# Ten fp32 weight pieces become split pieces, eighteen low parts come from ScalarE and an accumulating DMA, and 16 convolution taps change place

## The chip, the cores and the metric

The kernel runs on one core of a Trainium2 chip. The metric is the device time of one execution in microseconds. TensorE (PE) multiplies, VectorE (DVE), ScalarE (ACT) and GpSimd (POOL) do the rest, and SyncE (SP) only issues DMAs. GpSimd issues DMAs too, on a queue of its own. All engines run their own instruction list in order and meet at semaphores.

## The reference, cut to what matters

Two transformer blocks follow each other on 256 rows of 1024 columns. What the change touches is the first block: the normalized rows are projected by one weight matrix of 1024 x 5192, the result is cut into pieces, and from these come an index score with a top-64 choice, an attention over the chosen keys, and a causal depthwise convolution with 31 taps.

```python
h = modulate(rmsnorm(x, norm_mix_g[l]), sh_m, sc_m)
proj = h @ w_in[l]
q, k, v, qi, ki, wi, u, ga, gb = jnp.split(proj, split_at, axis=-1)
y_attn = dsa_attention(q, k, v, qi, ki, wi) @ w_attn_proj[l]
y_conv = conformer_conv(u, w_dw[l], b_dw[l], conv_ln_g[l], conv_ln_b[l]) @ w_conv_proj[l]
...
idx_logits = jnp.einsum('btjd,bsd->btjs', qib, k_idx32) * (IDX_DIM ** -0.5)
score = jnp.einsum('btj,btjs->bts', wb, jax.nn.relu(idx_logits))
_, sel = lax.top_k(score, topk)
```

All inputs and outputs are fp32.

## The kernel before

**Pieces.** Every weight is streamed in blocks of 1 MB into one of four raw buffers, and a block is two pieces of 128 x 1024 fp32, numbered 0 to 276 through the whole kernel. A piece serves two k-tiles and two row tiles, so four products of 128x128 by 128x512. An ordinary piece is split: ACT rounds it to fp32r into w_hi (`conv` in the ACT block, L1243), DVE subtracts to get the low part into w_lo (`conv` in the DVE block, L1712), and PE runs three fp32r matmuls for each product (`mm3`: high by high L569, high by low L570, low by high L571). w_hi and w_lo have four slots each (`RING`); ACT may fill a slot once PE has counted the piece four earlier in `piece_used`, DVE waits for `hi_ready`, PE for `lo_ready`, and SP loads a raw buffer again once the low part of its last piece is made.

**Native pieces.** Pieces 25 to 34 are not split: `native(p)` makes ACT and DVE skip them, and PE multiplies plain fp32 straight from the raw buffer (L602), with SP waiting for `piece_used` to load that buffer again.

**The stretch around the change** is the first block's projection and attention. For s = 3, 4, 5 and k = 0 to 3, PE runs piece 4s+1+k and then a few small products: the index logits (L737; the third of a group waits for ACT's relu of the first), turns of columns (L648), column sums (L723). ACT, at the same (s, k), first converts piece 4s+5+k, four ahead of PE, and then does the relus (L1364) or copies. DVE converts the same piece, then takes products of the modulation weights for s = 3 (L1788), index scores (L1915), and for s = 4 and 5 the rounds of the top-64 choice (`top_rounds`: max8 L1944, match-and-replace L1947) with convolution taps (L1926, L1930) between them. There are 124 taps (31 for each of four column groups), counted on by `conv_taps`.

Then comes the attention loop of 16 steps. DVE: a bias tile (L2029), the masked maximum (L2051), taps by `A1_TAPS[n]`, then the low part of piece 29+(n-1) and on. ACT: the exponential of step n+1 (L1331), the conversion of piece 29+n (two pieces, 29 and 30, at n = 1), the copy of the turned probabilities of step n (L1417). PE: the turn of step n (L810, waits for the exponential of n and for the copy of n-1), at even n the scores for n+2 and n+3 (L800), piece 26+n, the values of n-1 (L817). So native pieces 25 and 26 stand ahead of the loop and 27 to 34 in steps 1 to 8. After the loop the outputs are scaled (L2078), turned, and piece 41 begins.

**GpSimd's queue.** `ada_block(n)` loads 1 MB of modulation weights. Blocks 14 and 15 wait for DVE's products in s = 2, block 16 for those in s = 3, block 17 for `piece_used` of piece 34, since its buffer lies on the fp32 features that native pieces read. The late products of DVE in steps 11 on use blocks 16 and 17.

## Time and profile before

| | us |
|---|---|
| median of three runs | 949.65 |
| lowest, highest | 948.02, 950.03 |
| the profiled execution's own time | 949.03 |
| its span | 947.2 |
| TensorE busy in the span | 908.8 |
| VectorE busy | 627.1 |
| ScalarE busy | 457.7 |

The span is the profiled execution from its first to its last instruction; 1.8 us of its own time lie around it. Busy time is a share over stages with different limits, so the rows further down go by stretches. In timelines a row is start, duration, engine, line, operation, tiles and count; rows of one engine overlap a little, so the cost of an operation in a chain is the distance from its start to the next start.

### The profile page before, as it was taken

How to read it: one execution, taken by the hardware profiler on the slowest of the kernel's cores; microseconds unless marked ns; L12 is line 12 of the kernel's file. 1: busy time of each engine (PE TensorE's matmuls, PEld its weight loads, DVE VectorE, ACT ScalarE, POOL GpSimd, SP SyncE). 2: the span in 40 equal slices, each digit the busy share in tenths (PEclk: the TensorE clock that was granted, in tenths of full speed). 3: DMA queues.
4: the chain of work that ended last, by engine and by line, in shares of the span. 5: the costliest groups of instructions: out<-in, count | busy, mean ns of one | idle time of the engine just before them, and what ended most of it. 6: DMA issues, size and time to landing. Idle time of an engine off the chain costs nothing.

```text
span 947.2 us, 11986 instructions
## 1 busy us (share of the span) xinstructions
PE 908.8 (96%) x4235; PEld 730.6 (77%) x4235; DVE 627.1 (66%) x1022; ACT 457.7 (48%) x711; POOL 31.7 (3%) x42
## 2 busy tenths in 40 slices
PE   3999999899999999999999999999999999999997
PEld 3877754678788888887888777788888788888785
DVE  3897999988755555676757545788645665555444
ACT  0554523365554444543754555574535565555432
POOL 2110000010000000000000000000000000000000
PEclk9999999999999999999999999999999999999999
DMA  9999324566485555475555343455552376554531
GB/s 333 349 387 345 125 89 149 200 235 202 151 265 182 177 178 185 181 268 208 171 185 180 131 148 119 134 188 190 178 178 59 122 228 190 189 188 178 178 134 44
DMA packets 103030, 178.10 MB, mean 188 GB/s; under 512 B 6318, under 2 KB 52635, under 8 KB 102986
## 3 DMA queue, kind: packets, MB, share of 16 engines
q1 hardware_dynamic: 96138, 151.23, 47.7%
q0 software_dynamic: 6848, 26.28, 7.4%
q8 instruction: 27, 0.44, 0.2%
q14 instruction: 17, 0.14, 0.0%
HBM read 176.39 MB, written 1.05 MB: 187 GB/s over the span
## 4 chain that ended last, share of the span: by engine, by line
PE 72%; DVE 13%; issue 8%; DMA 4%; ACT 2%; SPq 0%; POOL 0%; DVEq 0%; POOLq 0%; ACTq 0%
PE bank L569 18%; PE bank L571 17%; PE bank L570 17%; PE bank L983 10%; DVE conv_out L1930 5%; DVE w_lo L1712 2%; ACT w_hi L1243 1%; DVE ada_acc L1788 1%; DMA raw_weights<-in_w_in 1%; DMA tap_rows<-in_w_dw 1%; PE bank L962 1%; PE bank L648 1%; DMA ada_raw<-in_w_ada 1%; PE bank L640 1%; PE bank L1186 1%
## 5 line engine op out<-in xcount | busy, mean ns | idle before, releaser
L1712 DVE TENSOR_TENSOR w_lo<-raw_weights,w_hi 128x1024 fp32r<-128x1024 f32 x267 | 324.2, 1222 | 225.7 <-ACT w_hi L1243 224.5
L1243 ACT ACTIVATE w_hi<-raw_weights 128x1024 fp32r<-128x1024 f32 x267 | 280.5, 1057 | 283.0 <-PE bank L571 200.5
L569 PE MATMUL bank<-w_hi,a_hi 128*128 128x512 f32 x808 | 323.4, 400 | 3.2 <-issue 1.3
L571 PE MATMUL bank<-w_hi,a_lo 128*128 128x512 f32 x808 | 315.9, 391 | 0.0
L570 PE MATMUL bank<-w_lo,a_hi 128*128 128x512 f32 x808 | 315.4, 390 | 0.0
L569 PEld LDWEIGHTS bank<-w_hi,a_hi 128*128 128x128 f32 x808 | 152.2, 188 | 38.8 <-issue 6.5
L571 PEld LDWEIGHTS bank<-w_hi,a_lo 128*128 128x128 f32 x808 | 152.0, 188 | 32.7
L570 PEld LDWEIGHTS bank<-w_lo,a_hi 128*128 128x128 f32 x808 | 152.4, 189 | 29.7 <-issue 0.2
L983 PE MATMUL bank<-w_hi,ff_hi 128*128 128x512 f32 x176 | 55.1, 394 | 0.8 <-DVE hidden_rows L2210 0.5
L983 PE MATMUL bank<-w_lo,ff_hi 128*128 128x512 f32 x176 | 54.3, 390 | 0.0
L983 PE MATMUL bank<-w_hi,ff_lo 128*128 128x512 f32 x176 | 54.2, 389 | 0.0
L1930 DVE SCALAR_TENSOR_TENSOR conv_out<-conv_in,conv_taps_T,conv_out 128x256 f32<-128x256 f32 x120 | 51.2, 481 | 0.0
L1331 ACT ACTIVATE probabilities<-masked_scores,row_stats 128x128 f32<-128x128 f32 (+1 forms) x32 | 14.5, 455 | 59.8 <-DVE row_stats L2051 43.7
L983 PEld LDWEIGHTS bank<-w_hi,ff_hi 128*128 128x128 f32 x176 | 32.7, 188 | 8.6 <-DVE hidden_rows L2210 0.9
L983 PEld LDWEIGHTS bank<-w_hi,ff_lo 128*128 128x128 f32 x176 | 33.0, 188 | 7.0
L983 PEld LDWEIGHTS bank<-w_lo,ff_hi 128*128 128x128 f32 x176 | 33.0, 188 | 6.9
L602 PE MATMUL bank<-raw_weights,feature_rows_early 128*128 128x512 f32 x80 | 36.5, 601 | 0.1
L602 PEld LDWEIGHTS bank<-raw_weights,feature_rows_early 128*128 128x128 f32 x80 | 14.5, 190 | 16.3 <-issue 16.0
L1788 DVE SCALAR_TENSOR_TENSOR ada_acc<-ada_start,row_stats,ada_acc 128x512 f32<-128x512 f32 x35 | 26.3, 750 | 1.0
L569 PE MATMUL bank<-w_hi,mem_hi 128*128 128x512 f32 x64 | 25.8, 403 | 0.0
L571 PE MATMUL bank<-w_hi,mem_lo 128*128 128x512 f32 x64 | 25.0, 391 | 0.0
L570 PE MATMUL bank<-w_lo,mem_hi 128*128 128x512 f32 x64 | 24.9, 390 | 0.0
(264 smaller groups left out, 846.0 us busy)
## 6 DMA issues: line engine op xcount, KB each, us to landing
raw_weights<-in_w_in SPq DMA_DIRECT2D x40, 1024.0 KB, 5.0
raw_weights<-in_w_ffn_in SPq DMA_DIRECT2D x44, 512.0 KB, 4.5
raw_weights<-in_w_gate_up SPq DMA_DIRECT2D x44, 512.0 KB, 4.5
ada_start<-in_w_ada POOLq DMA_DIRECT2D x11, 1024.0 KB, 11.1
raw_weights<-in_w_ffn_out SPq DMA_DIRECT2D x9, 1024.0 KB, 4.8
raw_weights<-in_w_down SPq DMA_DIRECT2D x9, 1024.0 KB, 4.8
ada_raw<-in_w_ada POOLq DMA_DIRECT2D x8, 1024.0 KB, 8.3
raw_weights<-in_w_out SPq DMA_DIRECT2D x8, 1024.0 KB, 5.0
```

Of the source, the lines that this page charges most:

```text
L569: pe.matmul(ps, hi[:, kt, ts], wh, start=start, stop=False)
L570: pe.matmul(ps, hi[:, kt, ts], wl, start=False, stop=False)
L571: return pe.matmul(ps, lo[:, kt, ts], wh, start=False, stop=stop)
L602: last = pe.matmul(ps, f_h1[:, kt, t * P:(t + 1) * P], w, start=(kt == 0), stop=(kt == 2 * n - 1))
L640: pe.matmul(bank[b][:, 0:SEQ], ident, const[:, 0:SEQ], start=True, stop=True)
L648: last = pe.transpose(bank[b0 + g][:, kk * SEQ + t * P:kk * SEQ + (t + 1) * P], src[:, t, c:c + P], ident)
L983: o = pe.matmul(bank[out_bank(t, c)][:], lhs[:, kt, ts], w[:, c * W:(c + 1) * W], start=(kt == 0 and n == 0), stop=(kt == KF - 1 and n == 2))
L1243: act.activation(w_hi[:, slot, 0:m], raw[:, b % RAW, half * PIECE:half * PIECE + m], ACT.Copy)\
L1331: act.activation(p_work[:, n % 2, 0, 0:keys], s_work[:, n % 2, 0, 0:keys], ACT.Exp, scale=-1.0, bias=stat[:, 32 + n % 2:33 + n % 2], accum ...
L1712: dve.tensor_tensor(w_lo[:, slot, 0:m], raw[:, b % RAW, half * PIECE:half * PIECE + m], w_hi[:, slot, 0:m], ALU.subtract).then_inc(lo_read ...
L1788: o = dve.scalar_tensor_tensor(out=slot, in0=w, scalar=c, in1=slot, op0=ALU.mult, op1=ALU.add)
L1930: dve.scalar_tensor_tensor(out=conv_out[:, g, :], in0=conv_in[:, g, k:k + SEQ], scalar=taps[:, g, k:k + 1], in1=conv_out[:, g, :], op0=ALU ...
```

## The change

Pieces 17 to 34 (`ADDED`) get their low part in a new way, and no piece is native any more. For such a piece ACT writes two tiles from the raw buffer: first the negated rounding into w_lo, then the rounding into w_hi. GpSimd waits for the first and issues a DMA that reads the same 512 KB of w_in from device memory again and adds it onto w_lo (L542 of the changed kernel). DVE skips the piece. PE waits for the high part and for that DMA. A piece's slot is its number modulo 4 for all pieces. SP loads a raw buffer again once ACT, and for ordinary pieces DVE, have read it. The 18 DMAs stand on GpSimd's queue behind modulation block 15 and ahead of block 16, and block 17 no longer waits for PE.

For ACT this is 28 more instructions of 128x1024 (18 negations, and high parts of ten pieces that were native). For DVE it is eight subtractions fewer (pieces 17 to 24). PE runs 120 fp32r matmuls in place of 40 plain ones. Of the 124 taps, 16 move from the attention loop to the rounds of the top-64 choice: one more in each of 16 rounds, and the loop has 7 a step in place of 9, ending one step later.

```diff
-NATIVE_FIRST, NATIVE_LAST = 25, 34
+ADDED = tuple(range(17, 35))
...
-A1_TAPS = (1,) + (9,) * 10 + (7,)
+A1_TAPS = (1,) + (7,) * 11 + (4,)
...
                 q = last_piece_of(b - RAW)
-                if native(q):
-                    sp.wait_ge(piece_used, q + 1)
-                else:
-                    sp.wait_ge(lo_ready, split_count(q) + 1 + i * step)
+                if added(q):
+                    sp.wait_ge(hi_ready, q + 1)
+                if not added(q) or not added(q - 1):
+                    sp.wait_ge(lo_ready, residue_count(q) + (not added(q)) + i * step)
...
-            if n == 17:
-                pool.wait_ge(piece_used, NATIVE_LAST + 1)
...
-        for n in range(14, 20):
+        for n in range(14, 16):
+            ada_block(n)
+        for p in ADDED:
+            s, j = (p - P_IN1) // 4, (p - P_IN1) % 4
+            pool.wait_ge(sem["negated"], added_count(p) + 1)
+            pool.dma_start(w_lo[:, p % RING, :].rearrange("p (k n) -> p k n", k=2),
+                           w2["w_in"].rearrange("(k p) n -> p k n", p=P)[:, 2 * j:2 * j + 2, IN1_COLS[s]:IN1_COLS[s] + W],
+                           accum_op=ALU.add).then_inc(added_landed[p % RING], 16)
+        for n in range(16, 20):
             ada_block(n)
...
-            if native(p):
-                b, half = block_of(p)
-                pe.wait_ge(raw_landed[b % RAW], 16 * (b // RAW + 1))
+            if added(p):
+                pe.wait_ge(hi_ready, p + 1)
+                pe.wait_ge(added_landed[p % RING], 16 * (1 + sum(q < p and q % RING == p % RING for q in ADDED)))
...
-                    if native(p):
-                        w = raw[:, b % RAW, half * PIECE + kk * W:half * PIECE + (kk + 1) * W]
-                        last = pe.matmul(ps, f_h1[:, kt, t * P:(t + 1) * P], w, start=(kt == 0), stop=(kt == 2 * n - 1))
-                    else:
-                        last = mm3(ps, kbase + kt, t, hi, lo, wh[:, kk, :], wl[:, kk, :], kt == 0, kt == 2 * n - 1)
+                    last = mm3(ps, kbase + kt, t, hi, lo, wh[:, kk, :], wl[:, kk, :], kt == 0, kt == 2 * n - 1)
...
+                if added(q):
+                    act.activation(w_lo[:, slot, :], raw[:, b % RAW, half * PIECE:(half + 1) * PIECE], ACT.Copy, scale=-1.0)\
+                        .then_inc(sem["negated"], 1)
...
-                    top_rounds(0, range(0, 1), 2)
+                    top_rounds(0, range(0, 1), 3)
...
-                    top_rounds(1, range(0, 2), 1)
+                    top_rounds(1, range(0, 2), 2)
```

**ScalarE, s = 3, k = 2 to s = 4, k = 0.** The relus are those of the index logits. Before:

```order
31 L1243 ACTIVATE w_hi<-raw_weights 128x1024
32 L1364 ACTIVATE relu_tile<-bank 128x128 x3
33 L1243 ACTIVATE w_hi<-raw_weights 128x1024
34 L1364 ACTIVATE relu_tile<-bank 128x128 x2
35 L1320 ACTIVATE z_projected<-bank 128x512 x2
36 L1243 ACTIVATE w_hi<-raw_weights 128x1024
37 L1364 ACTIVATE relu_tile<-bank 128x256 x3
```

After, in the same place:

```order
33 L1244 ACTIVATE w_lo<-raw_weights 128x1024
34 L1247 ACTIVATE w_hi<-raw_weights 128x1024
35 L1368 ACTIVATE relu_tile<-bank 128x128 x3
36 L1244 ACTIVATE w_lo<-raw_weights 128x1024
37 L1247 ACTIVATE w_hi<-raw_weights 128x1024
38 L1368 ACTIVATE relu_tile<-bank 128x128 x2
39 L1324 ACTIVATE z_projected<-bank 128x512 x2
40 L1244 ACTIVATE w_lo<-raw_weights 128x1024
41 L1247 ACTIVATE w_hi<-raw_weights 128x1024
42 L1368 ACTIVATE relu_tile<-bank 128x256 x3
```

Each group of relus now stands behind two conversions in place of one.

**ScalarE, steps 0 to 2 of the attention loop.** L1331 (L1335 after) is the exponential, L1417 (L1421) the copy of the turned probabilities. Before:

```order
49 L1331 ACTIVATE probabilities,row_stats<-masked_scores,row_stats 128x128 x2
50 L1417 ACTIVATE probabilities_T<-bank 128x128
51 L1331 ACTIVATE probabilities,row_stats<-masked_scores,row_stats 128x256
52 L1417 ACTIVATE probabilities_T<-bank 128x128
53 L1331 ACTIVATE probabilities,row_stats<-masked_scores,row_stats 128x256
54 L1417 ACTIVATE probabilities_T<-bank 128x256
```

After:

```order
65 L1335 ACTIVATE probabilities,row_stats<-masked_scores,row_stats 128x128 x2
66 L1421 ACTIVATE probabilities_T<-bank 128x128
67 L1335 ACTIVATE probabilities,row_stats<-masked_scores,row_stats 128x256
68 L1244 ACTIVATE w_lo<-raw_weights 128x1024
69 L1247 ACTIVATE w_hi<-raw_weights 128x1024
70 L1244 ACTIVATE w_lo<-raw_weights 128x1024
71 L1247 ACTIVATE w_hi<-raw_weights 128x1024
72 L1421 ACTIVATE probabilities_T<-bank 128x128
73 L1335 ACTIVATE probabilities,row_stats<-masked_scores,row_stats 128x256
74 L1244 ACTIVATE w_lo<-raw_weights 128x1024
75 L1247 ACTIVATE w_hi<-raw_weights 128x1024
76 L1421 ACTIVATE probabilities_T<-bank 128x256
```

Between an exponential and the copy that follows it there was nothing in steps 1 to 5; now there are four conversions in step 1 and two in each later one.

**VectorE, s = 4, k = 1**, two rounds of the top-64 choice. Before, and then after:

```order
91 L1712 TENSOR_TENSOR w_lo<-raw_weights,w_hi 128x1024
92 L1915 SCALAR_TENSOR_TENSOR score<-relu_tile,index_weights,score 128x256 x2
93 L1944 MAX top_81<-score 128x8
94 L1930 SCALAR_TENSOR_TENSOR conv_out<-conv_in,conv_taps_T,conv_out 128x256
95 L1947 MATCH_REPLACE score<-top_81,score 128x128
96 L1930 SCALAR_TENSOR_TENSOR conv_out<-conv_in,conv_taps_T,conv_out 128x256
97 L1944 MAX top_81<-score 128x8
```

```order
84 L1919 SCALAR_TENSOR_TENSOR score<-relu_tile,index_weights,score 128x256 x3
85 L1948 MAX top_81<-score 128x8
86 L1934 SCALAR_TENSOR_TENSOR conv_out<-conv_in,conv_taps_T,conv_out 128x256
87 L1951 MATCH_REPLACE score<-top_81,score 128x128
88 L1934 SCALAR_TENSOR_TENSOR conv_out<-conv_in,conv_taps_T,conv_out 128x256 x2
89 L1948 MAX top_81<-score 128x8
```

The subtraction is gone, and each round has one tap more.

## Rows read from the trace of the kernel before

**Rows 1.** The page: busy time by engine, and the chain's lines.

```profile
PE 908.8 (96%) x4235; PEld 730.6 (77%) x4235; DVE 627.1 (66%) x1022; ACT 457.7 (48%) x711; POOL 31.7 (3%) x42
...
PE bank L569 18%; PE bank L571 17%; PE bank L570 17%; PE bank L983 10%; DVE conv_out L1930 5%; DVE w_lo L1712 2%; ACT w_hi L1243 1%; DVE ada_acc L1788 1%; DMA raw_weights<-in_w_in 1%; DMA tap_rows<-in_w_dw 1%; PE bank L962 1%; PE bank L648 1%; DMA ada_raw<-in_w_ada 1%; PE bank L640 1%; PE bank L1186 1%
```

**Rows 2.** Windows of 10 us: stretch, length, busy by engine, PEclk, DMA share, GB/s.

```profile
100.00:110.00 10.00, 10.00 (x51) 6.99 (x50) 9.65 (x28) 5.07 (x10) 0.00 (x0) 1.00 0.32 105
...
150.00:160.00 10.00, 10.00 (x34) 4.96 (x33) 10.00 (x31) 2.69 (x9) 0.00 (x0) 1.00 0.33 107
...
170.00:180.00 10.00, 7.70 (x33) 6.00 (x32) 10.00 (x26) 2.55 (x7) 0.75 (x1) 0.84 0.86 313
```

**Rows 3.** Timeline of VectorE, from the index scores to the scaled outputs.

```profile
101.80 1.23 DVE L1712 TENSOR_TENSOR w_lo<-raw_weights,w_hi 128x1024 fp32r<-128x1024 f32 x1
102.94 0.48 DVE L1915 SCALAR_TENSOR_TENSOR score<-relu_tile,index_weights,constants 128x256 f32<-128x256 f32 x1
...
131.99 0.29 DVE L2029 SCALAR_TENSOR_TENSOR bias_tile<-constants,score 128x128 f32<-128x128 f32 x1
...
134.42 3.25 DVE L1930 SCALAR_TENSOR_TENSOR conv_out<-conv_in,conv_taps_T,conv_out 128x256 f32<-128x256 f32 x8
137.59 0.41 DVE L2051 CUSTOM_DVE_ANT_0 masked_scores<-bank,bias_tile 128x256 f32<-128x256 f32 x1
...
141.83 0.41 DVE L2051 CUSTOM_DVE_ANT_0 masked_scores<-bank,bias_tile 128x256 f32<-128x256 f32 x1
...
145.94 0.28 DVE L2051 CUSTOM_DVE_ANT_0 masked_scores<-bank,bias_tile 128x128 f32<-128x128 f32 x1
...
200.17 1.29 DVE L2078 TENSOR_TENSOR z_projected<-bank,row_stats 128x512 f32<-128x512 f32 x2
```

**Rows 4.** Timeline of ScalarE, s = 3 and 4, and step 7.

```profile
92.54 1.06 ACT L1243 ACTIVATE w_hi<-raw_weights 128x1024 fp32r<-128x1024 f32 x1 [0.47 <-PE bank L571]
93.50 0.43 ACT L1364 ACTIVATE relu_tile<-bank 128x128 f32<-128x128 f32 x2
...
101.67 0.64 ACT L1364 ACTIVATE relu_tile<-bank 128x256 f32<-128x256 f32 x2
...
138.05 0.51 ACT L1331 ACTIVATE probabilities<-masked_scores,row_stats 128x256 f32<-128x256 f32 x1 [3.58 <-DVE row_stats L2051]
...
138.56 0.26 ACT L1417 ACTIVATE probabilities_T<-bank 128x128 f32<-128x128 f32 x1
```

**Rows 5.** Timeline of TensorE: two logit groups, then pieces 22 to 26.

```profile
89.00 0.49 PE L737 MATMUL bank<-kiT,qiT 64*128 64x128 f32 x2 [0.36 <-ACT relu_tile L1364]
...
93.82 0.48 PE L737 MATMUL bank<-kiT,qiT 64*128 64x128 f32 x2 [0.95 <-ACT relu_tile L1364]
...
118.02 0.48 PE L569 MATMUL bank<-w_hi,a_hi 128*128 128x512 f32 x1
...
126.39 0.49 PE L800 MATMUL bank<-kT,qT 64*128 64x128 f32 x4
126.81 7.13 PE L602 MATMUL bank<-raw_weights,feature_rows_early 128*128 128x512 f32 x16
133.78 0.27 PE L810 MATMUL bank<-constants,probabilities 128*128 128x128 f32 x1
```

**Rows 6.** Timeline of TensorE: step 10, one piece behind a wait.

```profile
176.19 0.41 PE L810 MATMUL bank<-constants,probabilities 128*128 128x128 f32 x2 [2.25 <-ACT probabilities_T L1417]
...
176.95 0.79 PE L569 MATMUL bank<-w_hi,a_hi 128*128 128x512 f32 x1
...
181.36 0.33 PE L817 MATMUL bank<-z_projected,probabilities_T 128*128 128x64 f32 x2
```

**Rows 7.** Windows of 1 us, columns as in rows 2.

```profile
173.00:174.00 1.00, 0.95 (x6) 0.68 (x4) 1.00 (x2) 0.00 (x0) 0.00 (x0) 1.00 1.03 403
...
178.00:179.00 1.00, 1.00 (x4) 0.81 (x3) 1.00 (x2) 0.00 (x0) 0.00 (x0) 0.50 1.03 385
```

**Rows 8.** DMA issues from 60 to 215 us: KB each, median us to landing.

```profile
raw_weights<-in_w_in SPq DMA_DIRECT2D x12, 1024.0 KB, 5.0
ada_late<-in_w_ada POOLq DMA_DIRECT2D x4, 1024.0 KB, 8.2
ada_start<-in_w_ada POOLq DMA_DIRECT2D x4, 1024.0 KB, 5.9
...
gate_ffn_rows<-in_b_ada POOLq DMA_DIRECT2D x1, 512.0 KB, 6.8
```

More of the change, by code:

```diff
@@ L111, in last_piece_of, with added, added_count, residue_count @@
     return 2 * b + (b < 2)
-def native(p):
-    return NATIVE_FIRST <= p <= NATIVE_LAST
-def split_count(p):
-    return p - min(max(p - NATIVE_FIRST, 0), NATIVE_LAST + 1 - NATIVE_FIRST)
-def slot_freed(p):
-    return max(q for q in range(p) if not native(q) and split_count(q) == split_count(p) - RING) + 1
+def added(p):
+    return p in ADDED
+def added_count(p):
+    return sum(q < p for q in ADDED)
+def residue_count(p):
+    return p - added_count(p)
 N_H1, N_H2, N_FINAL1, N_M2, N_CR, N_F2, N_FINAL2 = range(7)
@@ L268, in build @@
     second_landed = [S(f"second_half_landed{i}") for i in range(RAW)]
+    added_landed = [S(f"added{i}_landed") for i in range(RING)]
     hi_ready, lo_ready, piece_used = S("hi_ready"), S("lo_ready"), S("piece_used")
@@ L1705, in conv @@
             for q in range(p, p + n):
[L1706 removed]
+                if added(q):
                     continue
                 b, half = block_of(q)
[L1709 to L1710 removed]
+                slot = q % RING
+                dve.wait_ge(hi_ready, q + 1 + i * 8)
                 m = KD * SMALL if q == P_SMALL else PIECE
```

39 lines of the change are left out of this document (17 added, 22 removed).

## Prediction

> **What bounds the kernel now.** I read the page first. TensorE is busy 96% of the span and the chain that ended last is mostly its matmul lines, but 5% of that chain is VectorE's convolution line L1930 and 2% its subtraction L1712 [rows 1]. That is about 45 us in which TensorE does not lead. The windows say where: from 100 to 180 us VectorE is busy 9.65 us or more of every ten, while TensorE, also full at first sight, drops to 7.7 of ten at 170 to 180 [rows 2]. The VectorE timeline settles it: from the first 256-wide index score at 102.94 to the bias tile at 131.99, and on to the scaled outputs at 200.17, it has hardly a gap, and every step of the attention loop shows ScalarE waiting 3.5 us for VectorE's maximum [rows 3, 4]. So this stretch, from 103 to 200 us, ends when VectorE's list ends; what TensorE saves in it is worth nothing by itself, and what leaves VectorE's list in it is worth its full time, unless something new comes late. Before 103 us TensorE leads (its only waits there are those for relus), and after 200 us it leads again.
>
> **TensorE, pieces 25 to 34.** Two native pieces ran from 126.81 to 133.78, 3.49 us each. Three split pieces ran from 118.02 to 126.39, 2.79 us each [rows 5]. The change is worth 10 x 0.70 = 7.0 us of TensorE's time. The cover is VectorE's list, so I price this at 0. It matters because a loop step of VectorE becomes shorter too, and TensorE has to keep up: a step on TensorE is a split piece of 2.79 us plus 0.5 to 0.7 us of turns, scores and values.
>
> **VectorE, subtractions.** One costs 101.80 to 102.94 = 1.14 us [rows 3]. Eight go. Five of them (pieces 17 to 21) stand ahead of 102.94, where VectorE does not lead: nothing, apart from the last one, which is in the next term. Three (22 to 24) stand in the full stretch: **-3.4 us**.
>
> **VectorE, taps.** Eight taps take 134.42 to 137.59, 0.39 us each [rows 3]. Sixteen of them move: +6.3 us before 131.99 and -6.3 us behind it. Both places are on the same full list, so this is 0 in the sum, but the loop begins later and its steps are shorter. Steps 2 and 3 now start 4.24 and 4.11 us apart (137.59, 141.83, 145.94) [rows 3]; two taps fewer make it 3.3 to 3.45 us.
>
> **ScalarE, 18 negations.** A conversion costs 92.54 to 93.50 = 0.96 us [rows 4]; a negation has the same shape and I take the same. ScalarE has room for 28 of them (27 us, with 5.07 and 2.69 us busy of ten, rows 2), but they stand in front of work that others wait for. In s = 3 the third index logit of a group waits for a relu that stands behind the conversion: TensorE waited 0.36 us at 89.00 and 0.95 us at 93.82 [rows 5]. Each wait grows by one negation, so TensorE reaches piece 17 about 1.9 us later. The relu that opens the 256-wide scores (101.67, done about 102.0) then stands behind one more negation: 102.0 + 1.9 + 1.0 = 104.9, in place of VectorE's start at 102.94, since the subtraction that filled the time until then is gone. **+1.9 us**, on the path. Two further groups (s = 4, k = 0 and 1) delay TensorE by another 1.9 us, which its shorter pieces absorb: it would end pieces 25 and 26 at 126.8 + 3.8 + 2 x 2.79 = 136.2, and VectorE's first bias tile stands at 131.99 + 1.9 - 3.4 + 6.3 = 136.8.
>
> **ScalarE in the loop.** In step 1 the copy that TensorE's next turn needs stands behind four conversions, 3.9 us, where there was nothing (138.05, then 138.56, rows 4). TensorE will stand still some 4 to 4.5 us ahead of the turn of step 2, once. VectorE does not wait for that: its maximum of step 4 needs scores that come right behind this turn, 0.7 to 1 us ahead of time by these numbers. But the clock may answer. Behind a standstill of 2.25 us the granted clock was 0.50, the lower of the two levels (1.2 GHz), and the piece took 176.95 to 181.36 = 4.41 us in place of 2.79 [rows 6, 7]. The same here costs 1.6 us, less the slack of 0.7 to 1: 0 to 0.9 us on VectorE's list. I take **+0.7 us**, near the upper end, because the standstill is longer than the one in the row.
>
> **GpSimd and the accumulating DMA.** No row has such a DMA. Nearest are 1 MB loads on the same queue, 5.9 and 8.2 us to landing (the latter beside other loads), and 6.8 us for 512 KB issued right behind one of 1 MB [rows 8]. A lower bound is half of the quiet load, 3 us; if reading both sides doubles the work of 512 KB to that of 1 MB, it is 5.9 to 8.2. I take 7 us, and keep 3 to 14 (twice the row beside other traffic, less the part that isn't data) for the range. What it may last: in the loop a slot goes round through one negation (0.96), the DMA, the piece on TensorE (2.79) and some 0.2 us of signals, in four steps. A step is therefore at least (L + 3.9)/4, which is 2.7 us at 7 us and 3.35 us at 9.5. Up to about **9.5 us** VectorE's step covers it: 0. The rate is near a limit too: 1 MB raw plus 2 x 512 KB added for two steps of 3.35 us is 313 GB/s of 403 seen [rows 7]; if the added bytes count twice it is 470, which does not fit, and the raw buffers, filled up to eight pieces ahead, cover only a part of it.
>
> The Trainium skill, DMA: Bandwidth & Descriptors, section Anatomy of one DMA, fits a GpSimd DMA as 2.0 us plus bytes over 436 GB/s. By that an estimate for 512 KB is 3.2 us, and 4.4 with both sides read; the row of 1 MB has 5.9 against 4.4 by the fit, so the trace is above it and I don't lean on it. By the fit the DMA would be covered with 5 us to spare and the sum would stay as it is.
>
> Behind the 18 issues stands modulation block 16, issued at 91.66 us before and some 60 us later now; it is used from 182.6 us on, and block 17 (170.8 before) comes earlier. Nothing. SP's raw loads are released earlier, at ScalarE's read. Nothing.
>
> **The sum:** -3.4 + 1.9 + 0.7 = -0.8 us. From the profiled execution's own 949.03 that gives 948.2. That execution was 0.6 us below the median of the three runs (949.65), so against the median I say **948.8 us**.
>
> **Rivals.** (1) *The low parts come late*, the case on the other side. It decides at about 9.5 us from issue to landing. Above it the pieces from 25 to 34 are paced by the ring: at 12 us a step is 3.98 us in place of 3.35, 0.63 x 8 = 5.0 us, to 953.8; at 10.5 us it is 2 us, to 950.9; at 14 us some 9. For it: an accumulating DMA must read its target too, 18 of them double the traffic, and 8.2 us was seen for 1 MB beside other loads. Against: 512 KB is half of that, and DMA is a third busy here [rows 2]. 0.22.
> (2) *ScalarE's queue does not delay the index logits*, or only once, for instance because relus find their logits late anyway. Then the whole -3.4 stays, with at most 0.4 from a subtraction that stood on the path at 101.80: 945.5 to 946.5. For it: ScalarE is idle half the time. Against: TensorE's 0.95 us at 93.82 is released by exactly that relu. 0.17.
> (3) *TensorE falls behind*: standstills ahead of the loop and in step 1 both drop the clock, and with 3.3 us of own work in a 3.35 us step nothing is caught up. Two dips of 1.6 us less one slack of 0.8: +2.4 in place of +0.7, so 950.5 to 952. For it: the row at 176 us. Against: ahead of the loop the standstill is under 2 us by my numbers. 0.11.
> (4) The forecast, 0.50, with an own range of 947.3 to 950.2: the three terms with the clock term between 0 and 0.9, and half a microsecond for hand-overs on either side.
>
> **How the numbers follow.** About 0.2%, 1.9 us, is what a measurement of this kernel can tell from no change. The forecast's case puts 0.10 below 947.75, 0.38 within, 0.02 above. Case 2 is faster (0.17). Case 1 gives 0.19 slower, 0.03 within. Case 3 gives 0.09 slower, 0.02 within. That is 0.27 faster, 0.43 within, 0.30 slower. The range of 946.4 to 953.5 leaves out half of case 2 and the upper half of case 1, some 0.19.
>
> **What would show it.** Right: VectorE has no gap of note from its first 256-wide index score (near 105) to the scaled outputs (near 199.3), its first bias tile stands near 136.8, loop steps are 3.3 to 3.45 us until step 6, the third logits of s = 3 wait 1.3 and 1.9 us for a relu, and TensorE stands still over 4 us ahead of the turn of step 2. Wrong: pieces (L569) that wait for a DMA onto w_lo, or a landing time above 9.5 us (rival 1); index scores that begin at 103 (rival 2); VectorE's maximum waiting for scores in steps 4, 6 and 8 with a granted clock of 0.50 just ahead (rival 3). A change of the span behind 205 us would be outside all of them.

## The result, and the profile after

The changed kernel's first four times have a median of 956.73 us (955.1 to 957.45), beside 948.89 us of the kernel before: a ratio of 1.0071, 95% interval 1.0057 to 1.0085. It is slower, where 0.8 us less was forecast, and it lies outside the range. Six more times of the same kernel (`after_again`) have a median of 955.23, a ratio of 1.0065 [1.0041, 1.0090]; over all ten it is 956.4, and that is meant below by "the changed kernel's" time. The kernel before was measured 89 times beside the experiments, with a median of 950.2. So the loss is 6 to 8 us.

The page of the profiled execution (957.45 us), busy time by engine and the first lines of the chain. They answer to [rows 1].

```profile
PE 908.5 (95%) x4275; PEld 742.8 (78%) x4275; DVE 618.1 (65%) x1014; ACT 484.1 (51%) x739; POOL 52.9 (6%) x60
...
PE 77%; issue 8%; DVE 7%; DMA 4%; ACT 3%; SPq 1%; POOL 0%; DVEq 0%; POOLq 0%; ACTq 0%
```

TensorE is as busy as before (908.8), although its pieces are shorter. The windows of 10 us say why; they answer to [rows 2], with the same columns.

```profile
100.00:110.00 10.00, 9.19 (x43) 6.57 (x43) 2.63 (x8) 6.25 (x11) 2.35 (x2) 0.94 0.85 196
150.00:160.00 10.00, 9.37 (x38) 7.42 (x38) 8.83 (x26) 6.98 (x15) 3.01 (x3) 0.71 1.06 223
170.00:180.00 10.00, 9.82 (x50) 7.73 (x49) 9.81 (x24) 4.40 (x10) 0.00 (x0) 1.00 1.08 309
```

From 100 to 110 us VectorE is busy 2.63 us in place of 9.65. From 150 to 160 the granted clock is 0.71, where it was 1.00, and the DMA engines are busy 1.06 in place of 0.33, three times as much, while the rate doubled (223 for 107 GB/s). VectorE's timeline (start, duration, engine, line, operation, tiles, count, idle time before and its releaser) answers to [rows 3]:

```profile
105.00 0.81 DVE L1919 SCALAR_TENSOR_TENSOR score<-relu_tile,index_weights,score 128x128 f32<-128x128 f32 x2 [4.47 <-ACT relu_tile L1368]
108.49 0.48 DVE L1919 SCALAR_TENSOR_TENSOR score<-relu_tile,index_weights,constants 128x256 f32<-128x256 f32 x1 [2.69 <-ACT relu_tile L1368]
...
140.66 0.29 DVE L2033 SCALAR_TENSOR_TENSOR bias_tile<-constants,score 128x128 f32<-128x128 f32 x1
...
161.03 0.42 DVE L2055 CUSTOM_DVE_ANT_0 masked_scores<-bank,bias_tile 128x256 f32<-128x256 f32 x1 [2.20 <-PE bank L803]
...
169.60 1.23 DVE L1716 TENSOR_TENSOR w_lo<-raw_weights,w_hi 128x1024 fp32r<-128x1024 f32 x1 [1.71 <-ACT w_hi L1247]
...
206.14 1.29 DVE L2082 TENSOR_TENSOR z_projected<-bank,row_stats 128x512 f32<-128x512 f32 x2
```

VectorE's list, which by the prediction paces this stretch, has gaps now, in which it waits for other engines. ScalarE's timeline, beside [rows 4], shows two kinds of new instructions ahead of what others wait for: two conversions ahead of relus, and four ahead of a copy.

```profile
95.42 1.06 ACT L1244 ACTIVATE w_lo<-raw_weights 128x1024 fp32r<-128x1024 f32 x1 [2.73 <-PE bank L578]
96.38 1.04 ACT L1247 ACTIVATE w_hi<-raw_weights 128x1024 fp32r<-128x1024 f32 x1
97.33 0.42 ACT L1368 ACTIVATE relu_tile<-bank 128x128 f32<-128x128 f32 x2
...
146.44 1.04 ACT L1244 ACTIVATE w_lo<-raw_weights 128x1024 fp32r<-128x1024 f32 x1
147.39 1.04 ACT L1247 ACTIVATE w_hi<-raw_weights 128x1024 fp32r<-128x1024 f32 x1
148.34 1.04 ACT L1244 ACTIVATE w_lo<-raw_weights 128x1024 fp32r<-128x1024 f32 x1
149.28 1.04 ACT L1247 ACTIVATE w_hi<-raw_weights 128x1024 fp32r<-128x1024 f32 x1
150.23 0.26 ACT L1421 ACTIVATE probabilities_T<-bank 128x128 f32<-128x128 f32 x1
```

And TensorE's timeline, beside [rows 5] and [rows 6]:

```profile
91.89 0.49 PE L740 MATMUL bank<-kiT,qiT 64*128 64x128 f32 x2 [1.11 <-ACT relu_tile L1368]
...
97.64 0.73 PE L740 MATMUL bank<-kiT,qiT 64*128 64x128 f32 x2 [1.89 <-ACT relu_tile L1368]
98.30 0.79 PE L576 MATMUL bank<-w_hi,a_hi 128*128 128x512 f32 x1
...
102.57 0.49 PE L740 MATMUL bank<-kiT,qiT 64*128 64x128 f32 x4
...
140.11 0.47 PE L576 MATMUL bank<-w_hi,a_hi 128*128 128x512 f32 x1 [1.70 <-DMA w_lo<-in_w_in]
...
150.63 0.66 PE L813 MATMUL bank<-constants,probabilities 128*128 128x128 f32 x2 [3.58 <-ACT probabilities_T L1421]
...
151.95 0.79 PE L576 MATMUL bank<-w_hi,a_hi 128*128 128x512 f32 x1
...
156.56 0.33 PE L820 MATMUL bank<-z_projected,probabilities_T 128*128 128x64 f32 x2
```

Piece 16 took 98.30 to 102.57 = 4.27 us behind a wait of 1.89, and piece 28 took 4.61 us behind one of 3.58; in [rows 5] a split piece takes 2.79. Both ran for most of their length at the lower clock (0.50, 1.2 GHz). TensorE waited three times for a low part, 3.4 us in all. In the second profile (after_again) the turn of step 2 waited 1.99 us and not 3.58, and a low part was waited for 2.08 us ahead of it. The DMA issues from 60 to 215 us, beside [rows 8]:

```profile
raw_weights<-in_w_in SPq DMA_DIRECT2D x13, 1024.0 KB, 9.1
w_lo<-in_w_in POOLq DMA_DIRECT2D x18, 512.0 KB, 9.5
```

**Where the 8.5 us of span went**, in five stages between the same instructions of both kernels. Their ends are the column sums of s = 3 (L723, L726 after), the first 256-wide index score, the first bias tile, the scaled outputs, and the end.

| stage, us | before | the sum said | after | after again |
|---|---|---|---|---|
| A start to column sums | 87.27 | 87.3 | 89.41 | 86.91 |
| B to the 256-wide scores | 15.67 | 17.6 | 19.08 | 17.51 |
| C to the bias tile | 29.05 | 31.9 | 32.17 | 33.73 |
| D to the scaled outputs | 68.18 | 62.6 | 65.48 | 64.72 |
| E to the end | 747.03 | 747.0 | 749.56 | 749.53 |
| span | 947.2 | 946.4 | 955.7 | 952.4 |

Of the 9.3 us between the sum and the first profile, 1.7 lie in B and C together, 2.9 in D, and 4.7 in A and E, where the change touches no instruction of TensorE, VectorE or ScalarE.

### The profile page after: what moved, and what is told of

Read it like the earlier page. It is cut to its first block, busy times and chain, and to the rows that moved or that the text cites. A ratio compares the mean times of both kernels' runs of the same rounds, so it can differ in the third digit from the quotient of the medians.

```text
span 955.7 us, 12126 instructions
## 1 busy us (share of the span) xinstructions
PE 908.5 (95%) x4275; PEld 742.8 (78%) x4275; DVE 618.1 (65%) x1014; ACT 484.1 (51%) x739; POOL 52.9 (6%) x60
## 4 chain that ended last, share of the span: by engine, by line
PE 77%; issue 8%; DVE 7%; DMA 4%; ACT 3%; SPq 1%; POOL 0%; DVEq 0%; POOLq 0%; ACTq 0%
PE bank L576 19%; PE bank L578 19%; PE bank L577 19%; PE bank L986 10%; DVE conv_out L1934 2%; ACT w_hi L1247 2%; DMA tap_rows<-in_w_dw 1%; DMA w_lo<-in_w_in 1%; DVE w_lo L1716 1%; PE bank L965 1%; DMA ada_raw<-in_w_ada 1%; PE bank L651 1%; DVE ada_acc L1792 1%; PE bank L643 1%; PE bank L1189 1%
## 5 line engine op out<-in xcount | busy, mean ns | idle before, releaser
L1716 DVE TENSOR_TENSOR w_lo<-raw_weights,w_hi 128x1024 fp32r<-128x1024 f32 x259 | 314.5, 1222 | 222.7 <-ACT w_hi L1247 221.5
L1247 ACT ACTIVATE w_hi<-raw_weights 128x1024 fp32r<-128x1024 f32 x277 | 290.9, 1056 | 274.5 <-PE bank L578 198.9
L576 PE MATMUL bank<-w_hi,a_hi 128*128 128x512 f32 x848 | 341.5, 403 | 6.7 <-DMA w_lo<-in_w_in 3.4
L578 PE MATMUL bank<-w_hi,a_lo 128*128 128x512 f32 x848 | 332.8, 392 | 0.0
L577 PE MATMUL bank<-w_lo,a_hi 128*128 128x512 f32 x848 | 332.2, 392 | 0.0
L576 PEld LDWEIGHTS bank<-w_hi,a_hi 128*128 128x128 f32 x848 | 160.7, 189 | 45.9 <-issue 12.5
L578 PEld LDWEIGHTS bank<-w_hi,a_lo 128*128 128x128 f32 x848 | 160.3, 189 | 34.8
L577 PEld LDWEIGHTS bank<-w_lo,a_hi 128*128 128x128 f32 x848 | 160.7, 189 | 31.2 <-issue 0.2
L1335 ACT ACTIVATE probabilities<-masked_scores,row_stats 128x128 f32<-128x128 f32 (+1 forms) x32 | 14.5, 453 | 35.1 <-DVE row_stats L2055 19.0
L1244 ACT ACTIVATE w_lo<-raw_weights 128x1024 fp32r<-128x1024 f32 x18 | 19.0, 1056 | 19.6 <-PE bank L578 19.5
L542 POOL DMA_DIRECT2D w_lo<-in_w_in x18 | 21.4, 1186 | 58.4 <-ACT w_lo L1244 58.4
```

The source lines that it names most:

```text
L542: pool.dma_start(w_lo[:, p % RING, :].rearrange("p (k n) -> p k n", k=2), w2["w_in"].rearrange("(k p) n -> p k n", p=P)[:, 2 * j:2 * j + 2 ...
L576: pe.matmul(ps, hi[:, kt, ts], wh, start=start, stop=False)
L577: pe.matmul(ps, hi[:, kt, ts], wl, start=False, stop=False)
L578: return pe.matmul(ps, lo[:, kt, ts], wh, start=False, stop=stop)
L1244: act.activation(w_lo[:, slot, :], raw[:, b % RAW, half * PIECE:(half + 1) * PIECE], ACT.Copy, scale=-1.0)\
L1247: act.activation(w_hi[:, slot, 0:m], raw[:, b % RAW, half * PIECE:half * PIECE + m], ACT.Copy)\
```

## Experiments

All times are medians; ratios are against the kernel before on the same chip, with a 95% interval. The experiments ran on several chips, and the median of the kernel before lay between 949.0 and 950.4 us on them, so between two experiments the ratios compare better than the times. In the expectations, theory Q says that the order in ScalarE's queue costs the time, theory D that the accumulating DMAs do.

**eight_negations: ScalarE's queue without any DMA.**

```diff
                 m = KD * SMALL if q == P_SMALL else PIECE
+                if 17 <= q <= 24:
+                    act.activation(w_lo[:, slot, :], raw[:, b % RAW, half * PIECE:(half + 1) * PIECE], ACT.Copy, scale=-1.0)
```

> The kernel before, with eight more instructions on ScalarE: ahead of the rounding of pieces 17 to 24 it also writes the negated rounding into w_lo, which VectorE's subtraction then overwrites. No DMA is added and the result is the same. Theory Q (ScalarE's queue): the third index logits of s = 3 wait 1.1 and 1.9 us instead of 0.36 and 0.95, the granted clock falls behind the second wait as it did in the changed kernel, and the time is 2 to 5 us above before (951 to 954). Theory D (the accumulating DMAs are the whole cause): the negations are hidden, the logits wait as before, 948.5 to 949.5.

957.0 us, ratio 1.0073 [1.0056, 1.0091]: as much as the change lost, from eight instructions on an engine that is half idle. The third logits waited 1.11 and 1.89 us, as Q said, but the price was above its 2 to 5. Stage B is 19.88, C 31.99, D 68.18 and E 746.77, so all of it, 7.2 us, was lost in B and C. The change lost 6.5 there, gained 2.7 to 3.5 in D and lost 2.5 in E, so the equal totals are made up differently. Windows of 5 us show two stretches with a fallen clock:

```profile
95.00:100.00 5.00, 5.00 (x16) 3.66 (x16) 3.43 (x6) 0.40 (x2) 0.00 (x0) 0.66 0.52 197
105.00:110.00 5.00, 5.00 (x18) 3.73 (x19) 4.79 (x17) 1.41 (x4) 0.00 (x0) 0.66 0.53 197
```

VectorE's subtraction, which this kernel keeps, is late too: it needs the rounding behind the negation. From 85 to 215 us VectorE waited 11.9 us for roundings, 5.1 before.

**late_only: no low part by DMA ahead of the loop.**

```diff
-ADDED = tuple(range(17, 35))
+ADDED = tuple(range(25, 35))
```

> The changed kernel with ADDED = 25 to 34 only: pieces 17 to 24 get their low part from VectorE again, so that no negation stands ahead of a relu. Theory Q: the logits of s = 3 and 4 wait as in the kernel before, no clock drop at 98 us; the delay of 5.4 us at piece 17 shrinks to what the start of the execution brings, and the time falls from 956.7 to 951 to 954, although VectorE has three subtractions (3.4 us) more on its full list. Theory D: the waits for w_lo at pieces 25, 26 and 30 stay, and the time stays above 955.5.

953.94 us, 1.0037 [1.0023, 1.0051]: in Q's range. B is back at 15.67, exactly that of before; C is 34.14, with three subtractions more. The waits for w_lo stayed at 2.4 us, and behind a standstill of 3.54 us at the loop's first turns came a stretch of 0.50 from 140 to 145 us.

**relus_between: ScalarE's order ahead of the loop.**

```diff
                         .then_inc(sem["negated"], 1)
+                if between is not None:
+                    between()
                 m = KD * SMALL if q == P_SMALL else PIECE
...
-                conv(P_IN1 + 4 * s + 4 + k)
+                relus = {(3, 1): (0, 3), (3, 2): (3, 6), (3, 3): (6, 8), (4, 0): (8, 11), (4, 1): (11, 13), (4, 2): (14, 16)}.get((s, k))
+                conv(P_IN1 + 4 * s + 4 + k, between=(lambda: relu(*relus)) if relus else None)
...
                 elif (s, k) == (3, 1):
-                    relu(0, 3)
```

> The changed kernel with ScalarE's order changed in s = 3 and 4: the relus of the index logits stand between a piece's negation and its rounding, in place of behind both. Theory Q: the third logits of s = 3 wait 0.4 and 1.0 us as in the kernel before, the clock does not fall at 98 us, VectorE's index scores start 3 to 4 us earlier, and the time is 952 to 954. Theory D: nothing changes, 956 to 957.

948.62 us, 0.9984 [0.9975, 0.9994]: 8 us better than the change by order alone, more than Q's 3 to 5. Both waits are those of before, and the clock stays up at 94 us:

```profile
89.17 0.48 PE L740 MATMUL bank<-kiT,qiT 64*128 64x128 f32 x2 [0.36 <-ACT relu_tile L1370]
...
93.99 0.49 PE L740 MATMUL bank<-kiT,qiT 64*128 64x128 f32 x2 [0.95 <-ACT relu_tile L1370]
```

B is 14.86, C 31.17: together 5.2 us less than in the changed kernel. The rest of the 8 us is not placed: in this profile E is 1.8 us shorter, since the clock did not fall near 600 us, and D 0.4 to 1.2.

**before_relus_ahead: the same idea in the kernel before.**

```diff
+                ahead = {(3, 1): (0, 2), (3, 2): (3, 5), (3, 3): (6, 8), (4, 0): (8, 10), (4, 1): (11, 13), (4, 2): (14, 16)}.get((s, k))
+                if ahead:
+                    relu(*ahead)
                 conv(P_IN1 + 4 * s + 4 + k)
...
                 elif (s, k) == (3, 1):
-                    relu(0, 3)
+                    relu(2, 3)
```

> The kernel before with ScalarE's order changed in s = 3 and 4: the first two relus of a group stand ahead of the conversion, the third behind it. If ScalarE's order ahead of the index logits is what decides, this kernel gains too: TensorE's waits of 0.36 and 0.95 us go, VectorE's 256-wide scores start about 1 us earlier, 947.5 to 948.8 where before is near 950. If VectorE's own list decides whatever the relus do: the same time as before.

955.67 us, 1.0061 [1.0045, 1.0077]: a miss of both. There VectorE subtracts what ScalarE has rounded, and its scores stand behind that subtraction. VectorE waited 11.5 us for roundings from 85 to 215 us, where it waited 5.1 before; B is 19.34, C 32.13, D 69.03. Its runs' mean granted clock is 0.9960 (0.9965 before), so this loss is waits. Here, where a subtraction waits for the rounding, the relus in front of it cost time; where the low part came from a DMA, they gained it.

**after_held: the same waits, with TensorE kept busy.**

```diff
+                if n in (2, 5):
+                    hold({2: 2, 5: 4}[n], 7)
                 if n >= 2:
                     pe.wait_ge(sem["relu_done"], n - 1)
```

> The changed kernel, with small matmuls whose result nobody reads put on TensorE ahead of the two third index logits that wait for a relu in s = 3 (two of 128x256 before the first, four before the second), so that TensorE is busy while it would wait. Theory C (the second wait costs its own length and a piece at the low clock): piece 16 takes 2.9 us in place of 4.3, and the time falls by 1.0 to 1.8 us, to 955 to 955.8. Theory without the clock: the same time, 956.5 to 957.

950.74 us, 1.0008 [0.9996, 1.0021], 5.7 us less than the changed kernel, far above the 1.0 to 1.8 expected. TensorE's timeline, the filler being L643 (four fillers, counted as eight):

```profile
93.13 1.99 PE L643 MATMUL bank<-constants 128*128 128x256 f32 x8
95.09 0.48 PE L742 MATMUL bank<-kiT,qiT 64*128 64x128 f32 x2
95.51 0.50 PE L576 MATMUL bank<-w_hi,a_hi 128*128 128x512 f32 x1
...
98.45 0.49 PE L742 MATMUL bank<-kiT,qiT 64*128 64x128 f32 x4
```

Piece 16 takes 2.94 us here. But in the profile B and C are together 51.11 us, as in the changed kernel, and the clock fell again a little later, to a mean of 0.66 from 105 to 110 us, although the fillers had left no wait of note on TensorE between 80 us and there but this one:

```profile
104.31 0.70 PE L742 MATMUL bank<-kiT,qiT 64*128 64x256 f32 x2 [0.81 <-ACT relu_tile L1370]
```

So one piece at full clock does not make 5.7 us, and the profile does not show where they were gained. The mean granted clock over all its runs is 0.9951, over the ten of the changed kernel 0.9910.

**taps_moved_before and taps_back: the taps alone.**

```diff
-A1_TAPS = (1,) + (9,) * 10 + (7,)
+A1_TAPS = (1,) + (7,) * 11 + (4,)
-                    top_rounds(0, range(0, 1), 2)
+                    top_rounds(0, range(0, 1), 3)
```

> The kernel before with only the 16 taps moved from the loop to the rounds of the choice (7 a step over 11 steps and 4, and one more tap in each of the 16 rounds). The prediction's step: both places are on VectorE's full list, so 0, within 1 us of before. Rival: the loop's steps of 3.49 us pieces on TensorE become as long as VectorE's shorter steps (native piece 3.49 + 0.6 = 4.1 us against 3.3), so that TensorE paces the loop from its later start, and up to 6 us are lost.

> The changed kernel with the 16 taps back in the loop (9 a step, two and one between the rounds). By the prediction (VectorE's list is full in both places) 0: 956 to 957.4. By the rival (TensorE waits at the loop's start and loses its clock there, and steps of 3.4 us leave the DMAs no time): bias tile near 134.5 instead of 140.7, steps of 4.1 us, no w_lo waits in the loop, 953 to 955.

taps_moved_before: 952.34 us, 1.0022 [1.0009, 1.0035], 2 us above before and not within 1. C grew by 5.08 us, so a tap between the rounds cost 0.32 us and not 0.39; D shrank by 3.64. TensorE, with native pieces, stood still ahead of the first turns and then ran at the lower clock:

```profile
140.09 0.47 PE L810 MATMUL bank<-constants,probabilities 128*128 128x128 f32 x1 [4.25 <-ACT probabilities L1331]
```

taps_back, the opposite in the changed kernel: 957.15 us, 1.0086 [1.0067, 1.0106]. B and C together are 49.69 in place of 51.24, so the 16 taps, 6.3 us of work, cost 1.6 us ahead of the loop, where VectorE waits for relus; D is 68.63 in place of 64.7 to 65.5. The rival's 953 to 955 was missed, and the interval overlaps that of the changed kernel, so only the stages show a difference. In neither kernel are the taps 0 by a cancellation of 6.3 with 6.3.

**both_orders, loop_only, negation_ahead: ScalarE's order in the loop.**

The change has, in a step: exponential, negation, rounding, copy of the turned probabilities. both_orders has exponential, copy, negation, rounding. loop_only and negation_ahead have negation, exponential, copy, rounding. both_orders and negation_ahead have the order of relus_between as well. The last one's edit:

```diff
+                early = loop_pieces(n) if tag == "a1_" else []
+                for q in early:
+                    negation(q)
                 if started <= n + 1 < len(STEPS):
                     softmax_exp(tag, n + 1)
-                weights(n)
+                if not early:
+                    weights(n)
...
                                ACT.Copy).then_inc(event(tag, "pT"), 1)
+                for q in early:
+                    rounding(q)
```

> The kernel of relus_between with one more change of order on ScalarE: in steps 1 to 5 of the attention loop the copy of the turned probabilities stands ahead of the conversions, so that TensorE's turn of step 2 no longer waits behind four of them. Theory Q: the wait of 3.1 us and the low clock behind it (0.83 in the ten us from 140) go, VectorE's wait of 1.46 us for scores in step 5 goes, and the time is 946.5 to 947.5. Theory R (the ring and the DMAs pace pieces 25 to 34 anyway, since a landing takes 9.6 us): waits for w_lo take the place, 948 to 949.

> The changed kernel with the new order of ScalarE in the loop alone (negation ahead of the exponential, rounding behind the copy); the relus stay behind the conversions. It prices the loop's part of the loss: the 3.6 us wait at the turn of step 2, the low-clock piece behind it and VectorE's 2.2 us for scores in step 5 go, so 953.5 to 955. If the loop's part is only late cover for what the front brings: 956 or more.

> The kernel of relus_between with another order of ScalarE in steps 1 to 5 of the loop: the negation stands ahead of the exponential (where ScalarE waits over 3 us for VectorE's maximum), the rounding behind the copy of the turned probabilities. So the DMA starts as early as the ring lets it, and TensorE's turn does not wait. If both the order and the landing time matter (theory Q and R together): no wait for a copy at the turn of step 2, waits for w_lo in the loop under 2 us in all where both_orders had 6, 946 to 947.5, the fastest of all. If the ring of four slots is what binds (landing 9.5 us plus 3.9 us of work for a slot): the waits for w_lo stay at 4 us or more, 948 to 950.

(What the first two expectations call step 5 in VectorE's wait for scores is step 6, counted from 0 as everywhere else.)

both_orders: 950.55 us, 1.0006 [0.9993, 1.0019]; the mechanism of theory R, above its 948 to 949. The copy is early, but every DMA starts later. TensorE's waits for w_lo, sum, count and longest, from 60 to 215 us, in both_orders:

```profile
PE bank L576 <- DMA w_lo<-in_w_in: 9.2, 6, 3.6
```

and in negation_ahead:

```profile
PE bank L576 <- DMA w_lo<-in_w_in: 2.8, 4, 1.3
```

loop_only, without the new order of the relus: 950.77 us, 1.0013 [1.0001, 1.0026], 5.6 below the changed kernel (5.2 by the ratios), where 1.4 to 2.9 were expected. negation_ahead: **945.19 us, 0.9951 [0.9935, 0.9968]**, faster than both kernels. D is 61.13 in each of the two, against 64.1 to 65.5 with the loop's old order and 67.7 in both_orders. The negation fills the time in which ScalarE waited for VectorE's maximum, its DMA lands behind that, and the copy waits for nothing.

**plain_dma: what adding costs a DMA.**

```diff
-                           w2["w_in"].rearrange("(k p) n -> p k n", p=P)[:, 2 * j:2 * j + 2, IN1_COLS[s]:IN1_COLS[s] + W],
-                           accum_op=ALU.add).then_inc(added_landed[p % RING], 16)
+                           w2["w_in"].rearrange("(k p) n -> p k n", p=P)[:, 2 * j:2 * j + 2, IN1_COLS[s]:IN1_COLS[s] + W]).then_inc(added_landed[p % RING], 16)
```

> The changed kernel with its 18 low-part DMAs as plain copies of the same 512 KB (no addition): the low parts of these pieces hold w_in itself, so the output is not the reference's. Theory D, in the form that the accumulation is what is dear: landing falls from a median of 9.5 us to 6 or less, the busy share of the 16 DMA engines between 90 and 180 us falls from over 1.0 to 0.6 to 0.7, TensorE no longer waits for w_lo at pieces 25, 26 and 30 (3.4 us in all), 952.5 to 954.5. Theory Q: the landing gets shorter but the time falls by 1 us or less, since those waits stand beside others.

953.61 us, 1.0038 [1.0024, 1.0053]. GpSimd's queue (packets, MB, share of 16 engines) and the issue row, from 60 to 215 us:

```profile
q0 software_dynamic: 7402, 18.98, 39.0%
...
w_lo<-in_w_in POOLq DMA_DIRECT2D x18, 512.0 KB, 4.5
```

and the window from 90 to 180 us:

```profile
90.00:180.00 90.00, 80.10 (x364) 61.10 (x365) 72.99 (x220) 54.71 (x97) 12.76 (x18) 0.92 0.77 250
```

The queue's row and the window in the changed kernel:

```profile
q0 software_dynamic: 7528, 19.47, 51.7%
```

```profile
90.00:180.00 90.00, 77.86 (x360) 58.72 (x360) 71.31 (x215) 55.29 (x97) 21.62 (x19) 0.94 1.02 241
```

Landing halves, the engines go from 1.02 to 0.77 busy at nearly the same rate, no piece waits for w_lo, and the time is 2.8 us under the changed kernel's, in theory D's range. But D is 64.10, against 64.7 to 65.5: the wait behind the four conversions grew to 4.05 us, and with the logits' waits it kept over half of the loss. So the slower landing of an adding DMA is worth some 2.8 us of the loss, and overlaps with the other parts.

**longer_range: four more pieces on negation_ahead.**

```diff
-ADDED = tuple(range(17, 35))
+ADDED = tuple(range(17, 39))
...
-        for n in range(16, 20):
+            if p in (22, 26):
+                ada_block(16 + (p == 26))
+        for n in range(18, 20):
```

> The kernel of negation_ahead with ADDED = 17 to 38 (four more pieces of the loop lose their subtraction, 1.14 us each on VectorE's full list in steps 7 to 10) and modulation blocks 16 and 17 issued behind the DMAs of pieces 22 and 26, so that they are not late. If the ring at 9.5 us of landing keeps up with steps of 3.35 us (the prediction's bound): steps 7 to 10 fall from 4.3 to 4.6 us to 3.3 to 3.5, and the time from 945.2 to 941 to 943. If DMA is the limit by then (engines over 1.0 busy, landing over 10.5 us): waits for w_lo grow to 5 us or more, 945 to 948.

949.96 us, 1.0008 [0.9996, 1.0021]: worse than either expectation. The waits for w_lo were 3.8 us, not the 5 or more of the second, and TensorE waited another 3.9 us for a rounding. Steps 7 to 10 did not shorten together, and both kinds of load came later:

```profile
raw_weights<-in_w_in SPq DMA_DIRECT2D x12, 1024.0 KB, 12.2
w_lo<-in_w_in POOLq DMA_DIRECT2D x22, 512.0 KB, 10.3
```

VectorE waited five times for scores, 5.5 us in all, and D is 65.68. This kernel also moved two 1 MB loads forward, so it doesn't tell the four DMAs from them.

**after_again and held_both: chance, and the clock alone.** after_again is the changed kernel unchanged. held_both is after_held with one more set of fillers, ahead of the turn of step 2:

```diff
+                if n == 2 and tag == "a1_":
+                    hold(7, 5)
                 if n >= 1:
                     pe.wait_ge(*after(tag, "pT", n))
```

> The changed kernel itself, unchanged, for a second profile and more times. In the first profile, 3.2 us of the 8.5 us of span stood ahead of the first instruction that the change touches, and 2.6 us behind 206 us, 1.6 of them one low-clock stretch at 600 us. If both are chance of single executions: times spread from 952 to 958, the first small product (L709) comes at 51.5 to 54 us, not at 55.2. If they belong to this program: L709 again at 55 us or later, the low clock again at 600 us, and all times at 955 to 957.5.

> The changed kernel with fillers on TensorE (small matmuls whose result nobody reads) at both kinds of standstill: those of after_held ahead of two index logits, and seven of 128x256 ahead of the turn of step 2. No order on ScalarE is changed, so all waits stay. If the prediction's sum missed the clock alone: mean granted clock 0.996 or more, VectorE waits under 1 us for scores in step 5, 948 to 949.5. If the waits themselves cost as much as the clock: no better than after_held, 950 to 952.

after_again: 952.37 to 959.67 us. Its first small product came at 51.82 us, so the late start was one execution's; the low clock near 600 us came again, and the times spread by 7 us. In the thirteen variants stage A spans 86.6 to 89.5 us, whatever their edit. held_both: 952.68 us, 1.0021 [1.0005, 1.0036], 949.1 to 956.3. Its profile has a granted clock of 0.997 and VectorE waits for no scores, but the median is worse than the 948 to 949.5 expected for that. It is 1.3 us above after_held by the ratios, whose intervals overlap, so whether the seven fillers cost something is open. Its loop is no shorter, though: D is 64.48, with no fall of the clock in it. In place of the scores, VectorE waits for a rounding, and TensorE waits 4.3 us in all for low parts. The longest of each kind:

```profile
159.77 0.47 PE L576 MATMUL bank<-w_hi,a_hi 128*128 128x512 f32 x1 [1.94 <-DMA w_lo<-in_w_in]
...
167.48 1.23 DVE L1720 TENSOR_TENSOR w_lo<-raw_weights,w_hi 128x1024 fp32r<-128x1024 f32 x1 [2.67 <-ACT w_hi L1251]
```

So what the loop loses, it does not lose by the clock alone; only another order on ScalarE brought D to 61.13.

The runs can be put together, since each has its mean granted clock. Call (1 - clock) x time the cost of the lower clock in a run: it is 3.3 us on average over 89 runs of the kernel before, 8.6 us over ten of the changed one. Over the 32 runs with ScalarE's order of the changed kernel (after, after_again, after_held, held_both), a line through time against that cost gives 948.0 us plus 0.89 of it. By this line the 5.3 us more are worth 4.7 us of the 6 to 8. But it is a fit over executions, with the fillers in 22 of them, and other runs speak for less. The same line through the 89 runs of the kernel before has a slope of 0.36, which makes it 1.9 us. eight_negations, with a cost of 5.7 us, only 2.4 above before, lost 7; held_both, at 3.7, lost 2. So falls of the clock are a part of the loss, whose size, some 2 to 5 us, is open, and the waits are the rest.

## Why the prediction was wrong, step by step

The mechanism was seen in part: the waits for relus, the standstill in the loop, the landing time of the DMA at its bound and the cover by VectorE's list all stand in the prediction, some with their right length. Two terms of the sum were far too small: +1.9 us for the delayed relus, which cost 5.2 by the stages, and +0.7 us for the loop's standstill, whose order on ScalarE costs 3.6 to 4.4. And the clock behind waits under 2 us was put at nothing.

**What bounds the stretch.** The reading of [rows 2 to 4] held for the kernel before, but it was carried over to a kernel in which it no longer held. VectorE waited 11.3 us for relus (six waits) from 85 to 215 us, 10.2 of them up to its first 256-wide score and 1.12 behind it. Its other gaps are 2.2 us for scores, 3.0 for roundings and 1.6 for a modulation block. (In the reading itself, 5% and 2% of the chain are 66 us of the span, not 45; VectorE was busy 9.45 us from 120 to 130, not 9.65; and ScalarE's waits for the maximum were 2.1 to 3.6 us. None of it carries the error.)

**Subtractions, -3.4, and relus, +1.9.** This is the first step that failed. The waits were right, their price was not. The logits waited 1.11 and 1.89 us, where the sum had 1.3 and 1.9, and B was 17.51 us in the profile in which the clock had not fallen by then, where 17.6 was forecast. B and C together were 51.25 and 51.24, against 49.5. With the relus between the conversions (relus_between) they are 46.03, so the delay of the relus costs 5.2 us there, falls of the clock behind it included, and not 1.9; the sum missed by 1.7 only, since without that delay the stretch would have been 1.6 us shorter than it had it. Of that, 1.2 us may be the taps, which cost 5.08 us between the rounds of the kernel before in place of 6.3.

**"Two further groups delay TensorE by another 1.9 us, which its shorter pieces absorb."** The size was near (0.81 and 0.77 us), the place was not. The shorter pieces, 25 and 26, come only behind s = 4, and the same relus feed VectorE's scores at once: it waited 1.12 us for one at 120.66. C is 31.17 with the relus between and 32.2 to 33.7 without, so this wait and falls of the clock lie in that difference; no run divides it between them.

**The clock, +0.7 once.** I named the standstill of 1.9 us and looked for a fall only behind the longer one in the loop, since the only row at hand had 2.25 us [rows 6, 7]; rival 3 had two falls at a chance of 0.11, argued away by "under 2 us". The clock did fall there in the first profile. A piece at the low clock lost 1.3 (piece 16) to 1.8 us (piece 28); what all falls together cost is open, some 2 to 5 us. The two dips of rival 3 and its sign, a maximum that waits for scores behind a clock of 0.50 (in step 6 of the three), came in the first profile, at a higher price than its 950.5 to 952.

**The loop's standstill, 4 to 4.5 us with a slack of 0.7 to 1.** This is the second step that failed, and by the stages it was mis-sized as much as the first. It came at 3.58 us, and its piece took 4.61. VectorE's maximum of step 6 then waited 2.20 us, and a later subtraction 1.71. D came out at 64.7 to 65.5 instead of 62.6. loop_only and negation_ahead show 61.13 without the standstill, so the prediction's steps of 3.3 to 3.45 us were right (they measured 3.2 to 3.45 where nothing waited) and the error is the price of the order that makes the standstill: 3.6 to 4.4 us, not 0.7. The sum priced it by the clock less a slack; held_both, without a fall of the clock in the loop, still has 64.48.

**The DMA, 7 us, covered up to 9.5.** It took 9.5 (median). That is the bound of rival 1 itself, and its sign, pieces that wait for w_lo, came too. Cover at that length is just true: at negation_ahead's order 2.8 us of waits on TensorE leave VectorE's loop without a gap until 184 us. Rival 1 is a part and not what decided: plain_dma, with 4.5 us, gains 2.8 us and keeps over half of the loss. What the text lacked is that the copy's place and the DMA's start compete on ScalarE (both_orders).

**Taps, 0.** Wrong in the kernel before, by 1.4 us in the stages and 2.1 by the ratio. In the changed one moving them gained some 2 us in the stages, which the times neither show nor exclude.

**Rival 2** said 945.5 to 946.5 if the relus were not delayed. relus_between has just that and took 948.6, with the loop's standstill still in it; with that gone too, negation_ahead took 945.2.

**Stages A and E.** A was chance. In E, some 1.7 us are one more fall, an estimate from a mean clock of 0.66 over 5 us. TensorE's timeline there and the window of 5 us behind it, before:

```profile
591.36 0.44 PE L1109 MATMUL bank<-constants,probabilities 128*128 128x128 f32 x2 [1.85 <-DVE probabilities L2323]
```

```profile
591.00:596.00 5.00, 4.64 (x25) 3.34 (x25) 3.09 (x10) 3.29 (x9) 0.00 (x0) 1.00 0.34 82
```

and after:

```profile
598.29 0.44 PE L1112 MATMUL bank<-constants,probabilities 128*128 128x128 f32 x2 [1.85 <-DVE probabilities L2327]
```

```profile
598.00:603.00 5.00, 4.71 (x16) 3.53 (x17) 3.05 (x11) 3.23 (x7) 0.00 (x0) 0.66 0.26 78
```

The wait is equal to the hundredth, and the clock fell behind one of them. In all sixteen profiles this wait is 1.83 to 1.86 us; eight have the fall, among them one of a variant of the kernel before (taps_moved_before). E without it is 746.8 to 747.0 for kernels of before's code and 747.2 to 747.9 for the changed one's; what makes this further half microsecond is open.

## What to carry to other kernels

An engine that is idle half the time is not free: what counts is what stands behind the new instruction in its queue, and eight more instructions of 0.96 us, most of them ahead of relus, cost 7 us here with no other change. Where an instruction starts a long transfer and others wait behind it, split the pair: put the part that starts the transfer into the engine's idle time, the part that is needed late behind the hand-over. Any new standstill of TensorE of 1 to 2 us should be priced as its length plus a chance of half a piece, wherever it is (here the clock fell behind waits of 0.81 to 1.89 us in some executions), and moves of work between two "full" places should be priced by who waits in each.

## What was not expected of the hardware

- The clock fell behind waits of 1.85 and 1.89 us in some executions and not in others, with the same wait ahead of it. It was only known behind 2.25 us from the kernel before. It fell behind shorter ones too: in eight_negations a second time near 106 us, where the last wait was one of 0.86 us; in after_held near 106 us behind 0.81; in plain_dma (and so in taps_back) behind 1.11, the first logits' wait:

```profile
89.85 0.79 PE L739 MATMUL bank<-kiT,qiT 64*128 64x128 f32 x2 [1.11 <-ACT relu_tile L1367]
...
90.00:95.00 5.00, 5.00 (x17) 3.66 (x18) 2.46 (x5) 0.33 (x2) 0.00 (x0) 0.67 1.14 378
```

- The kernel with more waits has the wider spread as well: 952.4 to 959.7 us for ten runs of the changed kernel, 947.9 to 951.7 for 89 of the kernel before.
- An adding DMA of 512 KB landed in 9.5 us, a plain one in 4.5 at the same place. An estimate of their share of the 16 engines' time in the 155 us takes off what the queue had in the kernel before, 16.1%: 35.6% with the addition (51.7 less 16.1) and 22.9% without (39.0 less 16.1), 1.55 times as much. The Trainium skill, Collectives: The Full Stack, section "The bandwidth ceiling: the fold count and why AG ≠ RS ≠ AR", says of a reduce-scatter in a ring of several cores that it is slower than an all-gather for the second source read of its addition, not for the adding itself, and gives it half the rate. A single adding DMA is another case; the trace agrees in direction, with 1.55 for the engines' time and 2.1 for the landing, and no run here tells the read from the addition.
- The plain raw loads beside it paid as well: 9.1 us to landing with the adding DMAs, 6.1 with plain ones, 5.0 with none.
